# Expert layer: tokens fetched as rows by index and turned, results kept as rows in HBM, in place of selection products

## The edit

- The token-major rows (htm) are written to a tensor in HBM before job 1's weights.
- For jobs 2 to 8 a small product of the selection with the token numbers gives the token number of each of the 96 places; VectorE makes them integers, GpSimd issues an indirect DMA that fetches the 96 rows of 4 KB, and TensorE turns them by eight transposes into the feature-major tile. The first job is still picked by products.
- The results of the first seven jobs (HELD = 7) are written from `yout` to rows in HBM. In the eighth job, two rows for each token (its first and second held result) are fetched by six indirect DMAs into the first two places of the weight ring, summed with their gates on VectorE, turned by 24 transposes and added to x. The eighth job, and any job in the run-time loop, is still put back by turned selection and scatter (`direct`).
- Before job 0's loop VectorE also works out the two row numbers and gates of each token.
- ScalarE takes the next job's tokens before the job's results instead of behind them.
- Several semaphores are merged into one that counts both events; this part of the diff is left out.

```diff
+HELD = NE - 1
...
+        slot0, valid, slot, slotw, slote = (at(mt0 + 234 + 21 * n, 3, HELD) for n in range(5))
+        tok_id = at(mt0 + 582, 3, NE)
+        fetched = scr.rearrange("p a b -> p (a b)")[:, 3 * T:3 * T + D]
+        pick2 = at(mt0 + 570, 6)
+        gate2 = at(mt0 + 576, 6)
...
+        rows_a, rows_b = (at(base + MSLOT * n, 3, D) for n in range(2))
...
+        slots = ctx.enter_context(nc.sbuf_tensor("slots", [128, 6], I32))
+        slot_row = ctx.enter_context(nc.sbuf_tensor("slot_row", [128, 2], I32))
+        h_hbm = nc.dram_tensor("token_rows", (T, D), F32, kind="Internal").ap()
+        y_hbm = nc.dram_tensor("expert_rows", (HELD * CAP, D), F32, kind="Internal").ap()
...
+        COMB = (5, 4, 7)
...
+            sp.wait_ge(S("tok_ev"), 6)
+            sp.dma_start(h_hbm.rearrange("(t p) d -> p t d", t=3), htm[0:T // 3, :, :]).then_inc(S("rows_out"), 16)
             for j in range(1, NE):
                 for f in range(FE):
                     sp.wait_ge(S("job"), (j - 1) * FE + f + 1)
                     sp.dma_start(ring3[f], io["moe"][j * FE + f]).then_inc(mslot_in[f], 16)
+                sp.wait_ge(S("y_ev"), j * 3)
+                for g in range(4):
+                    sp.dma_start(y_hbm[CAP * (j - 1):CAP * j, 256 * g:256 * g + 256].rearrange("(q s) d -> s q d", q=3),
+                                 yout[32 * g:32 * g + 32, :, :]).then_inc(S("rows_out"), 16)
             sp.wait_ge(S("joblist"), 1)
             extra = sp.value_load(jobi[0:1, 0:1], min_val=0, max_val=NJ - NE)
             with sp.If(extra > 0):
+                sp.wait_ge(S("comb_tr"), NB)
...
             def down(j, f):
                 pe.wait_ge(S("hev"), j * FE + f + 1)
                 if f == 0:
-                    wait(pe, "scat_ev", j * NB)
+                    wait(pe, "y_ev", j * 3)
+                    if not isinstance(j, int):
+                        pe.wait_ge(S("scat_ev"), (j - HELD) * NB)
...
-            def job(j):
+            def slot_tokens(j):
+
+                pe.wait_ge(S("sel"), j + 1)
+                for t, (a, b_) in enumerate(TOK):
+                    ins = pe.matmul(bank[7][0:CAP, 0:NE], sel[0:b_ - a, t, :], tok_id[0:b_ - a, t, :],
+                                    start=(t == 0), stop=(t == 2))
+                ins.then_inc(S("slot_tok"), 1)
+
+            def fetched_turned(j, half):
+
+                if half == 0:
+                    pe.wait_ge(S("rows_in"), 16 * j)
+                for q in range(4):
+                    n = 4 * half + q
+                    ins = pe.transpose(bank[4 + half][:, CAP * q:CAP * q + CAP], fetched[0:CAP, 128 * n:128 * n + 128],
+                                       ident[0:CAP, 0:CAP])
+                ins.then_inc(S("gath"), 1)
+
+            def combined_turned(n):
+
+                pe.wait_ge(S("combined"), 3)
+                if n >= 3:
+                    pe.wait_ge(S("comb_ev"), n - 2)
+                for t, (a, b_) in enumerate(TOK):
+                    ins = pe.transpose(bank[COMB[n % 3]][:, a:b_], rows_a[0:b_ - a, t, 128 * n:128 * n + 128],
+                                       ident[0:b_ - a, 0:b_ - a])
+                ins.then_inc(S("comb_tr"), 1)
+
+            def job(j, direct=False):
                 pe.wait_ge(S("xe_ev"), (j + 1) * 2)
                 for f in range(FE):
                     pe.wait_ge(mslot_in[f], (j + 1) * 16)
@@ -865,23 +912,35 @@
                     ins.then_inc(S("w13"), 1)
                     if f >= 1:
                         down(j, f - 1)
-                    if f == 3:
+                    if direct and f == 3:
                         turned_selection(j)
+                    if not direct and f == 3:
+                        slot_tokens(j + 1)
+                    if not direct and f >= 8 and f < 10:
+                        fetched_turned(j + 1, f - 8)
+                    if isinstance(j, int) and j == HELD and f >= 8:
+                        for n in range(3 * (f - 8), min(3 * (f - 7), NB)):
+                            if n == 0:
+                                pe.wait_ge(S("selt_ev"), 2)
+                            combined_turned(n)
                 down(j, FE - 1)
-                gather(j + 1, (0,))
-                scatter(j, 0)
-                gather(j + 1, (1,))
-                scatter(j, 1)
+                if direct:
+                    scatter(j, 0)
+                    scatter(j, 1)
 
             gather(0)
-            job(0)
-            for j in range(1, NE):
+            for j in range(HELD):
                 job(j)
+            job(HELD, direct=True)
             pe.wait_ge(S("joblist"), 1)
+            pe.wait_ge(S("comb_ev"), NB)
...
             with pe.If(extra > 0):
                 with pe.Fori(NE, extra + NE) as j:
-                    job(j)
+                    pe.wait_ge(S("selt_ev"), (j - HELD) * 2)
+                    pe.wait_ge(S("scat_ev"), (j - HELD) * NB)
+                    gather(j)
+                    job(j, direct=True)
...
-            def job(j):
+            def job(j, direct=False):
...
-                    if f == 4:
-                        act.wait_ge(S("sel_t"), j + 1)
-                        wait(act, "scat", j * NB)
+                    if direct and f == 4:
+                        act.wait_ge(S("sel_t"), j - HELD + 1)
+                        wait(act, "scat", (j - HELD) * NB)
                         n = 5 * (T // 3)
                         A(selt[:, 0:n], bank[7][:, 0:n], ACT.Copy).then_inc(S("selt_ev"), 1)
                         A(selt[:, n:3 * T], bank[4][:, 0:3 * T - n], ACT.Copy).then_inc(S("selt_ev"), 1)
+                if not direct:
+                    gathered(j + 1)
                 act.wait_ge(S("job"), (j + 1) * FE)
+                if isinstance(j, int):
+                    wait(act, "rows_out", 16 + j * 64)
                 for q in range(3):
                     A(yout[:, q, :], bank[DOWN[q]][:, 0:256], ACT.Copy).then_inc(S("y_ev"), 1)
-                gathered(j + 1)
 
             gathered(0)
-            job(0)
-            for j in range(1, NE):
+            for j in range(HELD):
                 job(j)
+            job(HELD, direct=True)
             act.wait_ge(S("joblist"), 1)
             extra = act.value_load(jobi[0:1, 0:1], min_val=0, max_val=NJ - NE)
             with act.If(extra > 0):
                 with act.Fori(NE, extra + NE) as j:
-                    job(j)
+                    gathered(j)
+                    job(j, direct=True)
             norm(5, 7, 96, lambda k: scr[:, k, :])
 
...
-            def pick(j):
-
-                dve.tensor_copy(cur[:, 0:3].unsqueeze(2), jr[:, :, bass.ds(j, 1)]).then_inc(S("curr"), 1)
-                dve.wait_ge(S("curr"), j + 1)
+            def pick(j, picks=None):
+
+                dve.tensor_copy(cur[:, 0:3].unsqueeze(2), jr[:, :, bass.ds(j, 1)]).then_inc(S("cur_job"), 1)
+                dve.wait_ge(S("cur_job"), j + 1 if picks is None else picks)
                 for t in range(3):
                     ins = TS(sel[:, t, :], iota_c, cur[:, t:t + 1], None, ALU.is_equal)
                 ins.then_inc(S("sel"), 1)
...
+            link(TS(valid[:, :, :], jr[:, :, 0:HELD], 0.0, None, ALU.is_ge))
+            link(STT(valid[:, :, :], jr[:, :, 0:HELD], float(CAP), valid[:, :, :], ALU.is_lt, ALU.mult))
+            link(TT(slot[:, :, :], jr[:, :, 0:HELD], slot0[:, :, :], ALU.add))
+            link(TT(slot[:, :, :], slot[:, :, :], valid[:, :, :], ALU.mult))
+            link(TT(slotw[:, :, :], valid[:, :, :], jg[:, :, 0:HELD], ALU.mult))
+            dve.tensor_reduce(pick2[:, 0:3], slot[:, :, :], AX, ALU.max)
+            link(dve.tensor_reduce(pick2[:, 3:6], slot[:, :, :], AX, ALU.add))
+            link(TT(pick2[:, 3:6], pick2[:, 3:6], pick2[:, 0:3], ALU.subtract))
+            for n in range(2):
+                link(TT(slote[:, :, :], slot[:, :, :], bc(pick2[:, 3 * n:3 * n + 3], HELD), ALU.is_equal))
+                link(TT(slote[:, :, :], slote[:, :, :], slotw[:, :, :], ALU.mult))
+                link(dve.tensor_reduce(gate2[:, 3 * n:3 * n + 3], slote[:, :, :], AX, ALU.add))
+            link(TS(pick2, pick2, -1.0, 0.0, ALU.add, ALU.max))
+            dve.tensor_copy(slots[:, :], pick2).then_inc(S("joblist"), 1)
+
+            def combined(t, n):
+
+                dve.wait_ge(S("rows_in"), 16 * HELD + 96)
+                link(TS(rows_b[0:n, t, :], rows_b[0:n, t, :], gate2[0:n, 3 + t:4 + t], None, ALU.mult))
+                STT(rows_a[0:n, t, :], rows_a[0:n, t, :], gate2[0:n, t:t + 1], rows_b[0:n, t, :], ALU.mult, ALU.add)\
+                    .then_inc(S("combined"), 1)
+
+            def combined_in(n):
+
+                dve.wait_ge(S("comb_tr"), n + 1)
+                b = bank[COMB[n % 3]]
+                STT(x[:, n, 0:SEQ], b[:, 0:SEQ], mod[:, 88 + n, 0:1], x[:, n, 0:SEQ], ALU.mult, ALU.add)
+                TT(smt[:, 1, n, :], b[:, SEQ:T], mod[:, 88 + n, 1:NC], ALU.mult).then_inc(S("comb_ev"), 1)
+
+            def job(j, direct=False):
```

(142 more changed lines are left out.)

## The program it belongs to

```python
def moe_swiglu(h, router_w, router_b, w1, w3, w2):
    logits = (h @ router_w + router_b).astype(jnp.float32)
    top_v, top_i = lax.top_k(logits, TOP_K)                 # TOP_K = 2, N_EXPERTS = 8
    gates = jax.nn.softmax(top_v, axis=-1)
    combine = jnp.sum(jax.nn.one_hot(top_i, N_EXPERTS, dtype=jnp.float32) * gates[..., None], axis=-2)
    y = jnp.zeros_like(h)
    for e in range(N_EXPERTS):
        y = y + combine[..., e:e + 1].astype(h.dtype) * swiglu(h, w1[e], w3[e], w2[e])
    return y
```

## Where the time went without the edit

| | before |
|---|---|
| median of 3 runs | 1309.18 us |
| profiled execution | 1305.69 us |
| span of the core in that profile | 1303.9 us |
| mean granted TensorE clock | 0.951 |
| TensorE busy | 1218.0 us (93%) |
| VectorE busy | 370.1 us (28%) |
| ScalarE busy | 216.7 us (17%) |
| GpSimd busy | 54.2 us (4%) |
| DMA moved | 274.78 MB, mean 211 GB/s |
| loads of expert weights | 88 of 1536 KB, median 8.7 us from issue to landing |
| chain that ended last | TensorE's products of the expert pieces 19%, down 10%, gather 3%, scatter 2%, turned selection 1% |

### Its profile

The page is one execution under the profiler, slowest core; times in us unless marked ns, Lnnn a source line. Parts: engine busy times, 40 slices in busy tenths (PEclk is TensorE's granted clock), DMA queues, the critical chain, the costliest instruction groups (busy, mean ns, idle before and its releaser), DMA issues. The chain is left out here.

```text
span 1303.9 us, 37757 instructions
## 1 busy us (share of the span) xinstructions
PE 1218.0 (93%) x17636; PEld 965.2 (74%) x17636; DVE 370.1 (28%) x989; ACT 216.7 (17%) x487; POOL 54.2 (4%) x92
## 2 busy tenths in 40 slices
PE   4899998989989999999969989999999999999996
PEld 1487777767648788888858857778788887878784
DVE  0817732313233100000047964402021120201202
ACT  2432122222220200010010131201010010100103
POOL 2000060002000000000020000000000000000000
PEclk8799998999999899999989979599999999999997
DMA  9523375757691933333260069487879778797801
GB/s 384 226 97 129 124 265 212 277 191 266 254 367 54 256 131 139 98 102 119 104 275 1 2 244 170 154 328 301 332 283 360 278 306 325 293 355 268 319 3 35
DMA packets 52765, 274.78 MB, mean 211 GB/s; under 512 B 22912, under 2 KB 23936, under 8 KB 27520
## 3 DMA queue, kind: packets, MB, share of 16 engines
q1 hardware_dynamic: 41792, 266.74, 55.0%
q10 hardware_dynamic: 9536, 1.41, 2.3%
q0 software_dynamic: 1280, 4.20, 0.9%
HBM read 267.74 MB, written 4.58 MB: 209 GB/s over the span
## 5 line engine op out<-in xcount | busy, mean ns | idle before, releaser
L863 PEld LDWEIGHTS bank<-arena 128*64 128x64 f32 x5632 | 238.7, 137 | 35.6 <-issue 33.5
L863 PE MATMUL bank<-arena 128*64 128x96 f32 x5632 | 255.1, 248 | 4.2 <-issue 3.4
L503 PE MATMUL bank<-arena 128*128 128x264 f32 x640 | 149.9, 396 | 1.3 <-ACT arena L1061 1.3
L503 PEld LDWEIGHTS bank<-arena 128*128 128x128 f32 x640 | 124.8, 196 | 26.6 <-issue 2.1
L821 PE MATMUL bank<-arena 128*32 128x256 f32 x2112 | 131.3, 382 | 0.0
L683 PE MATMUL bank<-arena 128*128 128x264 f32 x480 | 117.2, 398 | 2.7 <-DVE arena L1162 2.7
L1542 DVE TENSOR_TENSOR arena<-bank,arena 128x96 f32<-128x96 f32 x88 | 22.6, 257 | 318.7 <-ACT arena L1090 318.7
L686 PE MATMUL bank<-arena 128*128 128x264 f32 x480 | 111.9, 385 | 0.0
L683 PEld LDWEIGHTS bank<-arena 128*128 128x128 f32 x480 | 94.2, 197 | 20.7 <-issue 3.0
L606 PE MATMUL bank<-arena 64*64 64x64 f32 x2688 | 93.0, 222 | 11.8 <-issue 11.2
L606 PEld LDWEIGHTS bank<-arena 64*64 64x64 f32 x2688 | 86.1, 137 | 22.7 <-issue 22.2
(11 more groups left out here) (249 smaller groups left out, 946.2 us busy)
## 6 DMA issues: line engine op xcount, KB each, us to landing
arena<-in_moe SPq DMA_DIRECT2D x88, 1536.0 KB, 8.7
arena<-in_ada SPq DMA_DIRECT2D x56, 1024.0 KB, 7.1
arena<-in_up SPq DMA_DIRECT2D x22, 1024.0 KB, 5.6
arena<-in_rkv SPq DMA_DIRECT2D x12, 1024.0 KB, 4.9
arena<-in_pw SPq DMA_DIRECT2D x12, 1024.0 KB, 7.0
arena<-in_down SPq DMA_DIRECT2D x16, 704.0 KB, 4.1
arena<-in_wo SPq DMA_DIRECT2D x4, 1024.0 KB, 7.5
arena<-in_state POOLq DMA_DIRECT2D x8, 256.0 KB, 6.2
```

The lines of the kernel that those rows point to most:

```text
L503: ins = pe.matmul(b[:, 0:T], w[:, n % 2, k, :], rhs(k), start=(k == 0), stop=(k == NB - 1))
L863: ins = pe.matmul(bank[f % 2][c:c + 64, CAP * o:CAP * o + CAP], w[:, o, k, c:c + 64], h[:, k, 0:CAP], start=(k == 0), stop=(k == NB - 1))
```

## Timing with the edit

Faster: a run takes 3.8% less time than it did.

The changed kernel takes 1259.59 us (median of 4 runs, 1255.95 to 1261.57) against 1309.44 us (4 runs, 1303.42 to 1313.75): a ratio of 0.9619 with a 95% interval of 0.9575 to 0.9663, or 49.9 us less. The forecast was 1262 us. The profiled execution took 1255.95 us with a span of 1254.2 us; 1303.9 - 1254.2 = 49.7 us is what the traces have to explain.

A forecast was written before the change was run, and what follows sets the result against it. The prediction took TensorE to bound the expert stage: 69.7 us removed, less 12 and 3 us of added products, leaves 55; index work (3 to 4) and the last job (5) make it net about 47, so 1262 us, range 1245 to 1287.

The forecast's parts named there:

- removed: 69.7 us, all on the path: Expert stage, TensorE: eight gathers (35.6 us), seven of eight scatters (23.0) and turned selections (11.1) leave, 69.7 us in all.
- added: 1.7 us a job and 3 us once: Expert stage, TensorE: transposes and a small product add 1.7 us a job, 12 us for seven; 24 combined-row transposes 3 us.
- index work costs 3 to 4 us, partly hidden: Before job 0's first product: some 17 small chained VectorE operations add 3 to 4 us, partly hidden.
- the last job costs 5 us more: Last job: six fetches and row sums ahead of VectorE's gating products, and an uncovered copy of results, cost 5 us.
- a few us may come back as waits for weights or rows: Shortened jobs: at 377 GB/s of DMA, waits for weights or fetched rows may return a few us; rows have about 17.
- The other side, rows of 1 and 4 KB that hold the DMA engines to 312 GB/s: Expert stage: at 312 GB/s a job's 18.1 MB take 58 us, kernel about 1320 us; slower overall was given 0.06.

## Afterwards

### Why the prediction was right

The forecast was 1262 us, range 1245 to 1287, on the ground that TensorE bounds the expert stage. Measured were 1259.59 us against 1309.44.

**The main cause is that TensorE does less in each job, and nothing else took over.** A job's period, the time from the copy of one job's results to the next job's, fell from a least value of 55.0 us to one of 47.8 us. The timelines give the parts, from start to start: the two halves of a gather took 2 x 2.15 us, those of a scatter 2 x 1.55 and a turned selection 1.5, 8.9 us; the token-number product (0.6) and eight transposes (2 x 0.47) that came in take 1.55 us. That makes 7.3 us, where 7.2 are seen. Over seven periods it is 51.6 us: six times 7.2, 4.9 in the seventh, where the combined rows' transposes came in, and some 3.5 us of short holes in TensorE's stream, of which this execution of the changed kernel had fewer. With only the tokens picked by products again the period was 51.3 us, the 2.7 us more that a gather costs over its replacement. With half of the weights' bytes left out and TensorE's work kept, its least value stayed at 47.8 us.

**Step "removed: 69.7 us, all on the path": right in kind, 7 us too high.** Seven times 8.9 us, 62 us, left TensorE's order. The sum had 65.3 us for these, because it took the busy spans of the groups, 9.3 us a job, and these overlap their neighbours at the ends. The other 4.45 us are the gather behind the last job, which no job uses. It stood on TensorE's order, but it covered two waits; the kernel before without it had 0.6 us less between down and the last scatter product. Products that run in the shadow of a wait are worth their time minus that wait.

**Step "added: 1.7 us a job and 3 us once": right.** Measured were 1.55 us a job, and 2.5 us for the 24 transposes of the combined rows.

**Step "index work costs 3 to 4 us, partly hidden": all of it was hidden.** The 17 operations ran from 844.21 to 847.42 us on VectorE, while TensorE had two pieces of products in front of it. VectorE and TensorE of the changed kernel at that point:

```profile
847.26 0.17 DVE L1604 CAST slots<-arena 128x6 int32<-128x6 f32 x1
847.34 0.25 DVE L1645 TENSOR_TENSOR arena<-bank,arena 128x96 f32<-128x96 f32 x1
```

```profile
841.01 7.29 PE L910 MATMUL bank<-arena 128*64 128x96 f32 x128 [0.59 <-ACT arena L1139]
848.23 1.50 PE L840 MATMUL bank<-arena 128*32 128x256 f32 x24
```

Down of the first piece needs VectorE's product, which ended at 847.6; down started at 848.23, right behind TensorE's own products. There is no wait in front of it, but only 0.6 us were to spare.

**Step "the last job costs 5 us more": nothing was lost there.** The rows came late for VectorE and not for TensorE. VectorE of the changed kernel, sixth piece of the last job:

```profile
1204.28 0.26 DVE L1645 TENSOR_TENSOR arena<-bank,arena 128x96 f32<-128x96 f32 x1 [3.97 <-ACT arena L1149]
1208.72 0.75 DVE L1609 TENSOR_SCALAR arena<-arena 88x1024 f32<-88x1024 f32 x1 [4.19 <-DMA arena<-expert_rows,slots]
1209.51 1.28 DVE L1610 SCALAR_TENSOR_TENSOR arena<-arena 88x1024 f32<-88x1024 f32 x1
1210.71 0.25 DVE L1645 TENSOR_TENSOR arena<-bank,arena 128x96 f32<-128x96 f32 x1
```

VectorE stood 4.19 us, but a piece is 4.2 us of TensorE's time and VectorE's own product 0.26, so it was back before down asked for it: the product at 1210.71 was done by 1211.0, and down of that piece came at 1212.40. The period is 50.1 us, and eleven pieces of 4.23 us, the turned selection and the combined rows' transposes make 50.5, so no wait is left in it. The exposed copy and updates at the end cost about what the ninth gather did: 24.1 us behind the last copy before, 23.8 after.

**The sum came out close in part by luck.** The index term and this one were too high by about 8 us, the added products by 2, which made the forecast too slow; the removed products were too high by 7, which made it too fast. No term stood for the later start of the stage (3.6 us against the change), nor for the 1.4 us of job 1 and the 3.5 us of holes (for it), and these too work against each other. So the net forecast of 47 us stands against 49.9; the path and the bound were right, the single terms less so.

**Step "a few us may come back as waits for weights or rows": no such wait.** TensorE waited for no piece and for no fetched row; the rows landed 10.4 to 11.7 us after their issue and were turned 20.0 to 21.8 us after it, where the forecast had 17. The rate went to 379 GB/s, as forecast (377). What the transfers cost is smaller and of another form: with half of the bytes the same kernel had 287.6 and 287.7 us in the first six periods where the full one had 292.4 and 289.6, short holes in which TensorE waited for nothing that the profile shows; over all seven periods it was 339.2 and 340.1 against 342.4 and 339.6. The kernel before had such holes too, 391.2 - 7 x 55.0 = 6 us in seven periods, so they took nothing of the gain that can be seen.

**The other side, rows of 1 and 4 KB that hold the DMA engines to 312 GB/s, did not come.** With two of eleven weight pieces a job loaded twice they moved 412 GB/s, rows and all; only then did TensorE wait for weights and the kernel take 1287 us. In bytes a job is now 18.2 MB, 44 us at that rate, under a floor of 47.8.

Left open: what stops TensorE's stream for some tenths of a microsecond in the holes that the profile puts down to nothing, and why the first expert product comes between 837.3 and 842.0 us. The traces only place the latter: the spread is already there at the gate products of the first layer, which started between 361.0 and 369.9 us, two executions of one program at 361.8 and 368.1.

### What to carry to other kernels

Where one engine is busy in all of a stage, count the change by that engine's durations per period and check the period, not the total: here the rows of the kernel before gave 7.6 us, the trace showed 7.2, and single executions of one kernel differ by up to 14 us in all. Work whose only task is to pick, turn or place data can leave the bound engine for a DMA by index, as long as the fetch is asked for early enough (here 20 us ahead for one of 11) and the next bound is known; leave out of the sum what runs under a wait. A DMA share of 0.99 alone does not say that transfers bind: look for waits for their data, for a growing time to land, and try more or fewer bytes.

### What the runs showed of the hardware

- At a DMA share of 0.99 the engines moved 379 GB/s; with two of eleven pieces loaded twice they moved 411 to 413 GB/s for 300 us, with rows of 1 KB stored and rows of 4 KB fetched among the 12 KB ones. The time of a piece to land went from 9.7 to 22.2 us.
- An indirect fetch of 96 rows of 4 KB holds GpSimd 0.9 to 1.0 us and lands after 10.4 to 11.7 us beside the full weight stream, after 5.2 us (median) beside half of it.
- A float32 transpose of 96 x 128 into 96 columns took 0.47/4 = 0.12 us in a row of four at full clock, a row sum over 88 x 1024 elements on VectorE 0.75 + 1.28 us.
- With half of the weights' bytes the first six periods hardly scattered: five of six agreed to 0.01 us in one profile and four in the other, where the full stream gave 47.8 to 49.4 us. The longest hole of those two profiles, 1.5 us, stood where the DMA share was 1.0 at about 200 GB/s.
